# A hybrid attention layer on eight cores: a new order of work in the first two units, and two products and a rotation moved from GpSimd to VectorE

## The chip, the cores and the metric

The kernel runs on the 8 cores of one Trainium2 chip. Each core computes 128 of the 1024 output rows and exchanges nothing with the others. The metric is the device time of the slowest core in microseconds. Before the change it is 708.83 us, the median of 2 runs (706.25 to 711.41).

## The reference, cut to what matters

```python
h = concat([meta, x])                                   # 16 + 1024 rows, D_MODEL = 1024
hn = rmsnorm(h, norm_mix_g)
qa, ka, va, qb, kb, vb, ga, gb = split(hn @ w_in)       # 8 parts of 1024 columns
qa, ka = rope(qa), rope(ka)                             # 16 heads of 64, for the softmax branch
# branch A, per pair of heads: softmax(q k^T / 8, causal); a = p[0] - lam * p[1]; oa = a @ va
# branch B, per head, strictly causal, z = q k^T / 8 (stick breaking):
log_1m = log_sigmoid(-z); excl = reversed exclusive cumsum of log_1m
ob = exp(log_sigmoid(z) + excl) @ vb
merged = sigmoid(ga) * (rmsnorm(oa, subln_g) * (1 - lam_init) @ w_out_a) + sigmoid(gb) * (ob @ w_out_b)
h = h + merged @ w_out
h = h + square(relu(rmsnorm(h, norm_mlp_g) @ w_up)) @ w_down
return rmsnorm(h, norm_final_g)[16:]
```

## The kernel before, in words

Every core works out keys and values of all 1040 rows and queries of its own 128 rows. Attention runs in 8 units; a unit is two heads of branch A (A0, A1) and two of branch B (B0, B1). Each float32 operand is split into a high part in fp32r (ScalarE, a copy with a cast) and a low part (VectorE, the difference), and each product is three matmuls (low x high, high x low, high x high) over eight blocks of the inner dimension.

A unit has 16 products on TensorE: the queries (`P_Q`), three chunks of keys for A (`P_KA`) and three for B (`P_KB`), nine tiles of values (`P_V`). Each is done in two halves. Between them, at places that the tables `PE_FIRST`, `PE_SECOND` and `PE_LATER` give by product and half, stand the turn of the queries (`turn ... q`), the scores of the four heads, the turns of the probabilities in three groups per head (A, B0, B1), and their products with the values. The turns and values of unit 0's probabilities lie in unit 1's table (`w` is the unit before, `u` this one).

In unit 0 the rows are still being made. `norm_tiles` lists ten tiles: meta rows, eight tiles of `x`, and the core's own rows (`q`). For each, ScalarE squares and sums (L690), GpSimd makes the inverse root (L1324, L1326), VectorE scales (`scale`, L992), TensorE turns it (`turn_tokens`, L497), ScalarE copies the high part (`tokens_high`, L696) and VectorE subtracts for the low part (`tokens_low`, L999). `FIRST_PRODUCTS` is the order of the products of unit 0, `TURN_BEHIND` says behind which product a tile is turned, and `TOKENS_FOR` which tile's low part a product waits for.

The keys of A are rotated: ScalarE copies them out of PSUM (`copy_keys`, L730), SyncE's queue swaps halves of partitions by four transfers (`swap`, L444), VectorE multiplies with the cosine (`times_cos`, L1012), GpSimd with the sine (`times_sin`, L1331), VectorE adds (`add_sin`, L1018), then come the high copies and low parts (`keys_a_high` L737, `keys_a_low` L1025). The queries are rotated row-wise (`rotate_queries`, L391 to L397), on VectorE for unit 0 and on GpSimd for the others. The stick-breaking heads are: two sigmoids on ScalarE (L790, L792), a reversed running product on VectorE (`scan`, L1097), and a product of the two on GpSimd (`take`, L1337), before the turns of B0 and B1.

Weights come in slots of 512 KB through a ring of three raw buffers on SyncE's queue (`load_w`, L415). Each slot is split by ScalarE (`split`, L706) and VectorE (`split`, L1007). A load waits until VectorE has split the slot that was in its buffer. All these orders are written out by hand: each engine works through its own list and waits on semaphores, and everything behind a waiting instruction on that engine waits too.

After the units follow the gates and a last stage of dense products with 1 MB slots, in which the transfers are nearly always busy; the change does not touch it.

## Time and profile before

| what | value |
|---|---|
| median of 2 runs | 708.83 us (706.25 to 711.41) |
| the profiled execution | 707.93 us, span of its slowest core (5) 705.9 us |
| spans of the eight cores | 687.7 to 705.9 us |
| TensorE busy on core 5 | 676.1 us (96%) |
| VectorE, ScalarE, GpSimd busy | 503.7, 392.9, 106.8 us |
| granted TensorE clock, mean | 0.992 on the die of cores 0 to 3, 0.968 on the die of cores 4 to 7 |

The rows that follow are of core 5 where nothing else is said. Times count from the start of the span. A row of the timeline has the start, the duration, the engine, the line and the operation, output and inputs with their shapes, and, in brackets, how long the engine idled before it and what released it. Rows of TensorE overlap: a matmul's row runs until its end, while the next has begun.

### The profile page before, as it was taken

Reading aid. Unit: us, or ns where it says so; the run is one execution under the profiler, and the core shown is the slowest. Engines: PE = TensorE matmul, PEld = TensorE weight load, DVE = VectorE, ACT = ScalarE, POOL = GpSimd, SP = SyncE. Lnnn points to the kernel's source line nnn. Section 1 sums busy time; section 2 is a strip of 40 time slices with the busy share of each in tenths; the row PEclk is TensorE's granted clock in tenths of the full one; section 3 lists DMA queues with packets and bytes.
Section 4 is the critical chain, followed back from the end, with each engine's and each line's share of the span. In section 5 each row is a group of like instructions: output and inputs, shape, how many; then the busy total and the mean of one; then the engine's idle time right before and its main releaser. Section 6 shows DMA issues by size and latency. Waiting matters only on the chain.

```text
span 705.9 us, 11426 instructions; the slowest of 8 cores (687.7 to 705.9 us)
## 1 busy us (share of the span) xinstructions
PE 676.1 (96%) x4504; PEld 638.7 (90%) x4504; DVE 503.7 (71%) x714; ACT 392.9 (56%) x608; POOL 106.8 (15%) x104
## 2 busy tenths in 40 slices
PE   4998989999999999999999999999998999999995
PEld 3998889999999999999999999999996777888884
DVE  4868766766856776575677667567777899977882
ACT  5664725464545546454554545455467867766761
POOL 2220050023014103301410330141011100000000
PEclk9999999999999999999999999999999999888887
DMA  8834013012302311320221032023299899999930
GB/s 266 263 110 125 31 51 100 31 31 68 143 1 79 102 32 31 92 89 1 80 101 31 31 96 85 1 81 100 84 316 302 281 315 313 310 330 317 315 126 30
DMA packets 41269, 93.38 MB, mean 132 GB/s; under 512 B 4720, under 2 KB 18032, under 8 KB 39680
## 3 DMA queue, kind: packets, MB, share of 16 engines
q1 hardware_dynamic: 41216, 92.65, 41.5%
q8 instruction: 36, 0.59, 0.3%
q14 instruction: 17, 0.14, 0.1%
HBM read 87.85 MB, written 0.52 MB: 125 GB/s over the span
## 4 chain that ended last, share of the span: by engine, by line
PE 63%; issue 21%; DVE 5%; DMA 5%; SPq 2%; ACT 2%; POOL 1%; POOLq 0%; ACTq 0%; DVEq 0%
PE banks L573 8%; PE banks L572 8%; PE banks L574 8%; PE banks L552 7%; PE banks L551 7%; PE banks L553 7%; PE banks L630 3%; PE banks L653 2%; PE banks L611 2%; PE banks L612 2%; DMA w_raw<-in_w_units 2%; DMA rope<-rope 2%; DVE w_lo L1007 1%; SPq L415 1%; PE banks L649 1%
## 5 line engine op out<-in xcount | busy, mean ns | idle before, releaser
L572 PE MATMUL banks<-w_lo,hn_hi 128*128 128x256 f32 (+1 forms) x520 | 147.3, 283 | 0.0
L573 PE MATMUL banks<-w_hi,hn_lo 128*128 128x256 f32 (+1 forms) x520 | 146.8, 282 | 0.0
L574 PE MATMUL banks<-w_hi,hn_hi 128*128 128x256 f32 (+1 forms) x520 | 146.7, 282 | 0.0
L551 PE MATMUL banks<-hn_hi,w_lo 128*128 128x344 f32 (+1 forms) x384 | 125.6, 327 | 0.1
L552 PE MATMUL banks<-hn_lo,w_hi 128*128 128x344 f32 (+1 forms) x384 | 123.9, 323 | 0.0
L553 PE MATMUL banks<-hn_hi,w_hi 128*128 128x344 f32 (+1 forms) x384 | 123.4, 321 | 0.0
L574 PEld LDWEIGHTS banks<-w_hi,hn_hi 128*128 128x128 f32 (+1 forms) x520 | 97.5, 188 | 0.4
L572 PEld LDWEIGHTS banks<-w_lo,hn_hi 128*128 128x128 f32 (+1 forms) x520 | 97.2, 187 | 0.5
L573 PEld LDWEIGHTS banks<-w_hi,hn_lo 128*128 128x128 f32 (+1 forms) x520 | 97.3, 187 | 0.4
L1007 DVE TENSOR_TENSOR w_lo<-w_raw,w_hi 128x1024 fp32r<-128x1024 f32 x56 | 71.3, 1275 | 8.3 <-ACT w_hi L706 8.0
L1337 POOL TENSOR_TENSOR att<-att 128x1039 f32<-128x1039 f32 x16 | 33.3, 2079 | 268.7 <-DVE att L1097 268.7
L551 PEld LDWEIGHTS banks<-hn_hi,w_lo 128*128 128x128 f32 x384 | 72.8, 190 | 0.3 <-DVE hn_lo L999 0.3
L552 PEld LDWEIGHTS banks<-hn_lo,w_hi 128*128 128x128 f32 x384 | 72.8, 190 | 0.0
L553 PEld LDWEIGHTS banks<-hn_hi,w_hi 128*128 128x128 f32 x384 | 72.8, 190 | 0.0
L1048 DVE TENSOR_TENSOR v<-banks,v 128x256 fp32r<-128x256 f32 (+1 forms) x65 | 27.1, 417 | 55.6 <-ACT v L764 55.6
L764 ACT ACTIVATE v<-banks 128x256 fp32r<-128x256 f32 (+1 forms) x65 | 24.4, 376 | 69.7 <-PE banks L574 69.6
L706 ACT ACTIVATE w_hi<-w_raw 128x1024 fp32r<-128x1024 f32 x56 | 58.7, 1060 | 8.1 <-DMA w_raw<-in_w_units 7.7
L1057 DVE TENSOR_TENSOR at<-banks,at 128x384 fp32r<-128x384 f32 x72 | 39.9, 554 | 26.1 <-ACT at L777 25.5
L777 ACT ACTIVATE at<-banks 128x384 fp32r<-128x384 f32 x72 | 35.3, 491 | 39.9 <-PE banks L630 39.7
L1650 DVE TENSOR_TENSOR f_lo<-hn_raw,f_hi 128x2048 fp32r<-128x2048 f32 x21 | 48.1, 2288 | 6.8 <-ACT f_hi L1574 6.6
L1574 ACT ACTIVATE f_hi<-hn_raw 128x2048 fp32r<-128x2048 f32 x21 | 40.1, 1917 | 11.1 <-PE banks L1543 11.1
L1097 DVE TENSOR_TENSOR_SCAN att<-att,ones 128x1040 f32<-128x1040 f32 x16 | 37.3, 2329 | 12.6 <-ACT att L792 12.6
(238 smaller groups left out, 1475.9 us busy)
## 6 DMA issues: line engine op xcount, KB each, us to landing
hn_raw<-in_w_rows SPq DMA_DIRECT2D x31, 1024.0 KB, 12.0
w_raw<-in_w_units SPq DMA_DIRECT2D x58, 512.0 KB, 5.1
f_raw<-in_w_rows SPq DMA_DIRECT2D x10, 1024.0 KB, 12.6
att<-in_x SPq DMA_DIRECT2D x6, 512.0 KB, 11.7
rope<-rope SPq DMA_DIRECT2D x64, 43.0 KB, 1.9
first_raw<-in_w_rows SPq DMA_DIRECT2D x2, 1024.0 KB, 8.4
rope<-in_w_units SPq DMA_DIRECT2D x3, 512.0 KB, 5.6
mask<-in_w_units SPq DMA_DIRECT2D x3, 512.0 KB, 8.0
```

The source lines that it names most:

```text
L551: pe.matmul(out, lo(slot, k, P), x_hi, start=(k == 0), stop=False)
L552: pe.matmul(out, hi(slot, k, P), x_lo, start=False, stop=False)
L553: mm = pe.matmul(out, hi(slot, k, P), x_hi, start=False, stop=(k == KT - 1))
L572: pe.matmul(out, x_hi, lo(slot, k % 4, 2 * P), start=(k == 0), stop=False)
L573: pe.matmul(out, x_lo, hi(slot, k % 4, 2 * P), start=False, stop=False)
L574: mm = pe.matmul(out, x_hi, hi(slot, k % 4, 2 * P), start=False, stop=(k == KT - 1))
L706: act.activation(parts(n)[0], raw(n)[0], ACT.Copy).then_inc(w_hi_done, 1)
L1007: dve.tensor_tensor(parts(n)[1], raw(n)[0], parts(n)[0], ALU.subtract).then_inc(w_lo_done, 1)
L1057: dve.tensor_tensor(at[:, ring, 1, :], ps[:, T_BANK, 0:TILE_GROUP * P], at[:, ring, 0, :], ALU.subtract).then_inc(t_lo_done, 1)
L1097: dve.tensor_tensor_scan(r, r, ones[:, 0:1].broadcast_to([P, L]), 1.0, ALU.mult, ALU.mult).then_inc(scanned, 1)
L1574: act.activation(as_in(rows.place(n), high_part(n)), runs_of(rows.place(n)), ACT.Copy).then_inc(w_hi_done, 1)
L1650: dve.tensor_tensor(as_in(rows.place(n), low_part(n)), runs_of(rows.place(n)), as_in(rows.place(n), high_part(n)), ALU.subtract).then_inc( ...
```

## The change

It has five parts.

- The core's own rows become tile 8 of the ten and the last tile of `x` tile 9. The queries' product of unit 0 comes ahead of the last chunk of keys for A, their turn behind that chunk. Copies, splits and the rotation for them move up with it on ScalarE and VectorE.
- On SyncE's queue the mask and the seventh weight slot are issued behind the first swap instead of ahead of it. The mask has a semaphore of its own, awaited by VectorE ahead of the first `add_mask`.
- VectorE makes the two products `take` of unit 0 and the rotation of unit 1's queries; GpSimd makes them from unit 1 (`take`) and unit 2 (rotation) on.
- On VectorE the running product of B0 stands ahead of the split of unit 1's first key weights, the turned tiles' low parts ahead of the next splits.
- On ScalarE two splits of unit 1's weights move one or two places back.

```diff
-FIRST_PRODUCTS = [P_V, P_V + 1, P_V + 2, P_KA, P_KB, P_V + 3, P_KA + 1, P_KB + 1, P_KA + 2, P_Q, P_KB + 2, *range(P_V + 4, PRODUCTS)]
+FIRST_PRODUCTS = [P_V, P_V + 1, P_V + 2, P_KA, P_KB, P_V + 3, P_KA + 1, P_KB + 1, P_Q, P_KA + 2, P_KB + 2, *range(P_V + 4, PRODUCTS)]
 PE_FIRST = {
-    (6, 1): [("turn", "u", "q", 0)],
+    (3, 1): [("turn", "u", "q", 0)],
...
-TOKENS_FOR = {P_KA: 3, P_KB: 3, P_KA + 1: 6, P_KB + 1: 6, P_KA + 2: 8, P_KB + 2: 8, P_Q: KEY_TILES} | {P_V + t: t for t in range(KEY_TILES)}
+TOKENS_FOR = {P_KA: 3, P_KB: 3, P_KA + 1: 6, P_KB + 1: 6, P_Q: KEY_TILES - 1, P_KA + 2: KEY_TILES, P_KB + 2: KEY_TILES}
+TOKENS_FOR |= {P_V + t: t for t in range(KEY_TILES - 1)} | {PRODUCTS - 1: KEY_TILES}
...
-    norm_tiles = ["meta"] + list(range(SEQ // P)) + ["q"]
+    norm_tiles = ["meta"] + list(range(SEQ // P - 1)) + ["q", SEQ // P - 1]
...
+    def take(engine, u, head):
+
+        z, rest = SCORE_BUF[head], REST_BUF[head]
+        engine.wait_ge(scanned, 2 * u + (1 if head == "B0" else 2))
+        engine.tensor_tensor(att[:, z, 0:L - 1], att[:, z, 0:L - 1], att[:, rest, 1:L], ALU.mult).then_inc(taken, 1)
...
-        sp.wait_ge(n_turned, 2)
-        sp.dma_start(mask[:, :], a["mask"]).then_inc(tables, 16)
...
-        for n in range(EARLY, UNIT_SLOTS + 1):
+        for n in range(EARLY, UNIT_SLOTS):
             load_w(n)
         swap(0, 0)
+        sp.wait_ge(n_turned, 2)
+        sp.dma_start(mask[:, :], a["mask"]).then_inc(mask_loaded, 16)
+        load_w(UNIT_SLOTS)
         swap(0, 1)
...
                 values_high(0, 3)
+                split(S_FIRST_Q)
                 copy_keys(0, 1)
             elif n == 8:
+                split(S_FIRST_Q + 1)
                 keys_a_high(0, 0)
-                split(S_FIRST_Q)
-                split(S_FIRST_Q + 1)
             elif n == 9:
                 keys_b_high(0, 1)
+        copy_queries(0)
         keys_a_high(0, 1)
...
-        copy_keys(0, 2)
-        split(slot_no(1, S_Q))
-        copy_queries(0)
...
+        copy_keys(0, 2)
+        turned_high(0, "q", 0)
+        split(slot_no(1, S_Q))
         keys_b_high(0, 2)
-        turned_high(0, "q", 0)
         keys_a_high(0, 2)
...
         values_high(0, 8)
-        split(slot_no(1, S_KB))
         sigmoids(0, "B1")
         copy_queries(1)
         turned_high(0, "A", 0)
-        split(slot_no(1, S_V))
+        split(slot_no(1, S_KB))
...
+                split(S_FIRST_Q)
                 times_cos(0, 0)
                 add_sin(0, 0)
             elif n == 9:
+                split(S_FIRST_Q + 1)
                 keys_a_low(0, 0)
-                split(S_FIRST_Q)
-                split(S_FIRST_Q + 1)
...
+        dve.wait_ge(q_tables, 2 * 16)
+        rotate_queries(dve, 0)
         keys_a_low(0, 1)
...
+        turned_low(0, "q", 0)
         split(slot_no(1, S_Q))
-        dve.wait_ge(q_tables, 2 * 16)
-        rotate_queries(dve, 0)
         times_cos(0, 2)
         add_sin(0, 2)
         keys_b_low(0, 2)
-        turned_low(0, "q", 0)
         keys_a_low(0, 2)
...
         add_mask(0, "B1")
+        scan(0, "B0")
         split(slot_no(1, S_KA))
-        scan(0, "B0")
         values_low(0, 8)
-        split(slot_no(1, S_KB))
         turned_low(0, "A", 0)
-        split(slot_no(1, S_V))
+        take(dve, 0, "B0")
         turned_low(0, "A", 1)
         scan(0, "B1")
+        split(slot_no(1, S_KB))
         turned_low(0, "A", 2)
+        rotate_queries(dve, 1)
+        take(dve, 0, "B1")
+        split(slot_no(1, S_V))
         times_cos(1, 0)
         add_sin(1, 0)
+        turned_low(0, "B0", 0)
         split(slot_no(1, S_V + 1))
-        turned_low(0, "B0", 0)
...
-        take(0, "B0")
-        for u in range(1, UNITS + 1):
+        for c in range(len(K_CHUNKS)):
+            times_sin(1, c)
+        take(pool, 1, "B0")
+        for u in range(2, UNITS + 1):
```

How the rows of VectorE stand where the first key sum, own rows and last tile meet in unit 0 (`hq_lo` is the low part of own rows, `hn_lo` of a token tile, `ob` and `q_first` the split weights of the first queries), before:

```order
L1167 TENSOR_SCALAR o_gain<-o_gain 128x1
L1012 TENSOR_TENSOR rope<-rope,tables 128x352
L1018 TENSOR_TENSOR rope<-rope 128x352
L992 SCALAR_TENSOR_TENSOR att<-att,n_rstd,x_rows 128x1024
L999 TENSOR_TENSOR hn_lo<-banks,hn_hi 128x4x128 x2
L1025 TENSOR_TENSOR k_stack<-rope,k_stack 64x352 x2
L1007 TENSOR_TENSOR ob<-w_raw,ob 128x1024
L1007 TENSOR_TENSOR q_first<-w_raw,q_first 128x1024
L999 TENSOR_TENSOR hq_lo<-banks,hq_hi 128x512 x2
```

and with the change:

```order
L1175 TENSOR_SCALAR o_gain<-o_gain 128x1
L1015 TENSOR_TENSOR ob<-w_raw,ob 128x1024
L1020 TENSOR_TENSOR rope<-rope,tables 128x352
L1026 TENSOR_TENSOR rope<-rope 128x352
L1000 SCALAR_TENSOR_TENSOR att<-att,n_rstd,x_rows 128x1024
L1007 TENSOR_TENSOR hq_lo<-banks,hq_hi 128x512 x2
L1015 TENSOR_TENSOR q_first<-w_raw,q_first 128x1024
L1033 TENSOR_TENSOR k_stack<-rope,k_stack 64x352 x2
L1007 TENSOR_TENSOR hn_lo<-banks,hn_hi 128x4x128 x2
```

The own rows' low parts and the queries' splits have moved ahead of the last token tile's low parts.

VectorE again, from the last chunk of the fourth head's mask on, at the start of unit 1 (the row with `ones` is the running product `scan`, `w_lo` a split, `at` a turned group's low part), before:

```order
L1097 SCALAR_TENSOR_TENSOR att<-att,ones 128x1040
L1048 TENSOR_TENSOR v<-banks,v 128x4x64
L1007 TENSOR_TENSOR w_lo<-w_raw,w_hi 128x1024
L1057 TENSOR_TENSOR at<-banks,at 128x384
L1007 TENSOR_TENSOR w_lo<-w_raw,w_hi 128x1024
L1057 TENSOR_TENSOR at<-banks,at 128x384
L1097 SCALAR_TENSOR_TENSOR att<-att,ones 128x1040
L1057 TENSOR_TENSOR at<-banks,at 128x384
L1012 TENSOR_TENSOR rope<-rope,tables 128x352
```

and with the change:

```order
L1105 SCALAR_TENSOR_TENSOR att<-att,ones 128x1040
L1015 TENSOR_TENSOR w_lo<-w_raw,w_hi 128x1024
L1056 TENSOR_TENSOR v<-banks,v 128x4x64
L1065 TENSOR_TENSOR at<-banks,at 128x384
L404 TENSOR_TENSOR att<-att 128x1039
L1065 TENSOR_TENSOR at<-banks,at 128x384
L1105 SCALAR_TENSOR_TENSOR att<-att,ones 128x1040
L1015 TENSOR_TENSOR w_lo<-w_raw,w_hi 128x1024
L1065 TENSOR_TENSOR at<-banks,at 128x384
L392 TENSOR_TENSOR q_twice<-o_part,cos_q 128x2x64
```

Of the splits that stood ahead of the first two low parts, one (the first key weights, which before stood ahead of the first row shown) is left, now behind the running product; the row L404 is the product that GpSimd made before.

SyncE's queue, from the last small table on, before:

```order
L434 DMA lam_in<-in_lambda_k 128x64
L436 DMA mask<-in_mask 128x1041
L415 DMA w_raw<-in_w_units 128x1024 x3
L444 DMA rope<-rope 32x352 x4
L444 DMA rope<-rope 32x344 x4
```

and with the change:

```order
L441 DMA lam_in<-in_lambda_k 128x64
L422 DMA w_raw<-in_w_units 128x1024 x2
L449 DMA rope<-rope 32x352 x4
L455 DMA mask<-in_mask 128x1041
L422 DMA w_raw<-in_w_units 128x1024
L449 DMA rope<-rope 32x344 x4
```

The first swap stands behind two weight slots, and no longer behind the mask and a third.

## Rows read from the trace of the kernel before

**Rows 1.** The page: span, and busy time, share and instructions of each engine.

```profile
span 705.9 us, 11426 instructions; the slowest of 8 cores (687.7 to 705.9 us)
...
PE 676.1 (96%) x4504; PEld 638.7 (90%) x4504; DVE 503.7 (71%) x714; ACT 392.9 (56%) x608; POOL 106.8 (15%) x104
```

**Rows 2.** Stretches of TensorE: bounds, length, busy (matmuls), granted clock, DMA share, GB/s.

```profile
120.00:530.00 410.00, 409.87 (x3106) 1.00 0.24 74
```

**Rows 3.** Timeline of TensorE, 47 to 104 us.

```profile
48.16 1.09 PE L497 MATMUL banks<-ident,att 128*128 128x128 f32 x8 [0.74 <-DVE att L992]
...
54.04 0.39 PE L524 MATMUL banks<-ob,hq_hi 128*128 128x256 f32 x1 [0.63 <-DVE hq_lo L999]
...
56.98 0.32 PE L551 MATMUL banks<-hn_hi,w_lo 128*128 128x344 f32 x1
...
60.60 0.31 PE L553 MATMUL banks<-hn_hi,w_hi 128*128 128x344 f32 x1
61.29 0.66 PE L621 MATMUL banks<-ident,q_twice 128*128 128x128 f32 x4 [0.38 <-DVE q_twice L397]
...
65.43 0.43 PE L611 MATMUL banks<-k_stack,qt_lo 128*128 128x352 f32 x1 [0.63 <-DVE qt_lo L1054]
...
78.02 0.43 PE L611 MATMUL banks<-k_stack,qt_lo 128*128 128x352 f32 x1 [0.44 <-DVE att L1073]
...
85.01 0.49 PE L630 MATMUL banks<-ident,att 128*128 128x128 f32 x3
...
90.17 0.55 PE L630 MATMUL banks<-ident,att 128*128 128x128 f32 x3 [2.75 <-DVE at L1057]
...
103.29 0.66 PE L621 MATMUL banks<-ident,q_twice 128*128 128x128 f32 x4 [0.64 <-DVE at L1057]
```

**Rows 4.** Timeline of VectorE, 45 to 51 us.

```profile
45.02 0.53 DVE L1012 TENSOR_TENSOR rope<-rope,tables 128x352 f32<-128x352 f32 x1 [1.24 <-DMA rope<-rope]
...
46.83 1.28 DVE L992 SCALAR_TENSOR_TENSOR att<-att,n_rstd,x_rows 128x1024 f32<-128x1024 f32 x1
48.02 1.28 DVE L999 TENSOR_TENSOR hn_lo<-banks,hn_hi 128x512 fp32r<-128x512 f32 x2
49.34 1.05 DVE L1025 TENSOR_TENSOR k_stack<-rope,k_stack 64x352 fp32r<-64x352 f32 x2
```

**Rows 5.** SyncE's queue at 24 us, then the mask's time to landing.

```profile
23.92 4.03 SPq L436 DMA_DIRECT2D mask<-in_mask  x1
...
mask<-in_mask SPq DMA_DIRECT2D x1, 520.5 KB, 16.6
```

**Rows 6.** Timeline of VectorE: the first of the rotation's five instructions.

```profile
60.16 0.28 DVE L391 TENSOR_TENSOR q_twice<-o_part,cos_q 128x128 f32<-128x128 f32 x1
```

**Rows 7.** Timeline of VectorE, 68 to 100 us.

```profile
67.95 1.36 DVE L1073 SCALAR_TENSOR_TENSOR att<-banks,mask 128x352 f32<-128x352 f32 x3
...
82.94 1.22 DVE L1007 TENSOR_TENSOR w_lo<-w_raw,w_hi 128x1024 fp32r<-128x1024 f32 x1
84.08 2.32 DVE L1097 TENSOR_TENSOR_SCAN att<-att,ones 128x1040 f32<-128x1040 f32 x1
...
86.63 3.02 DVE L1007 TENSOR_TENSOR w_lo<-w_raw,w_hi 128x1024 fp32r<-128x1024 f32 x1
...
99.74 0.52 DVE L1012 TENSOR_TENSOR rope<-rope,tables 128x352 f32<-128x352 f32 x1 [3.36 <-DMA rope<-rope]
```

**Rows 8.** Timeline of GpSimd at 86.5 us.

```profile
86.54 2.03 POOL L1337 TENSOR_TENSOR att<-att 128x1039 f32<-128x1039 f32 x1 [23.51 <-DVE att L1097]
```

**Rows 9.** The stretch of TensorE from 91.3 us on core 5, then on core 3.

```profile
91.30:94.70 3.40, 3.40 (x14) 0.51 0.00 0
...
91.30:94.70 3.40, 3.40 (x26) 1.00 0.08 22
```

**Rows 10.** The stretch of TensorE from 602 us on core 5.

```profile
602.00:702.00 100.00, 96.34 (x384) 0.81 0.75 240
```

**Rows 11.** Span and mean granted clock of core 0.

```profile
core 0: 692.9 us, clock 0.990
```

More of the change, by code:

```diff
@@ L289, in stage_attend @@
     ident_zeroed, ident_made, zeroed = s.sem("ident_zeroed"), s.sem("ident_made"), s.sem("zeroed")
-    tables, q_tables, lam_loaded = s.sem("tables"), s.sem("q_tables"), s.sem("lam_loaded")
+    tables, q_tables, lam_loaded, mask_loaded = s.sem("tables"), s.sem("q_tables"), s.sem("lam_loaded"), s.sem("mask_loaded")
     lam_step, lam_exp = s.sem("lam_step"), s.sem("lam_exp")
@@ L894, in _ @@
         turned_high(0, "A", 2)
-        split(slot_no(1, S_V + 1))
+        split(slot_no(1, S_V))
         copy_keys(1, 1)
         turned_high(0, "B0", 0)
+        split(slot_no(1, S_V + 1))
         keys_a_high(1, 0)
@@ L1165, in _ @@
             elif n == 8:
-                dve.wait_ge(tables, 4 * 16)
+                dve.wait_ge(tables, 3 * 16)
                 dve.tensor_scalar(o_gain[:, :], o_gain[:, :], 1.0 - LAM_INIT, None, ALU.mult)
                 dve.wait_ge(zeroed, 4)
+                split(S_FIRST_Q)
                 times_cos(0, 0)
@@ L1199, in _ @@
         values_low(0, 4)
+        dve.wait_ge(mask_loaded, 16)
         add_mask(0, "A0")
@@ L1209, in _ @@
         add_mask(0, "B1")
+        scan(0, "B0")
         split(slot_no(1, S_KA))
-        scan(0, "B0")
         values_low(0, 8)
-        split(slot_no(1, S_KB))
         turned_low(0, "A", 0)
-        split(slot_no(1, S_V))
+        take(dve, 0, "B0")
         turned_low(0, "A", 1)
         scan(0, "B1")
+        split(slot_no(1, S_KB))
         turned_low(0, "A", 2)
+        rotate_queries(dve, 1)
+        take(dve, 0, "B1")
+        split(slot_no(1, S_V))
         times_cos(1, 0)
         add_sin(1, 0)
+        turned_low(0, "B0", 0)
         split(slot_no(1, S_V + 1))
-        turned_low(0, "B0", 0)
         keys_a_low(1, 0)
@@ L1331, in times_sin @@
             pool.tensor_tensor(rope[:, 2 + j % 2, 0:n], rope[:, 2 + j % 2, 0:n], sin[:, k0:k0 + n], ALU.mult).then_inc(sin_done, 1)
-        def take(u, head):
-            z, rest = SCORE_BUF[head], REST_BUF[head]
-            pool.wait_ge(scanned, 2 * u + (1 if head == "B0" else 2))
-            pool.tensor_tensor(att[:, z, 0:L - 1], att[:, z, 0:L - 1], att[:, rest, 1:L], ALU.mult).then_inc(taken, 1)
         pool.memset(ident[:, :], 0.0).then_inc(ident_zeroed, 1)
@@ L1345, in _ @@
             rstd(n)
-        pool.wait_ge(tables, 4 * 16)
+        pool.wait_ge(tables, 3 * 16)
         for c in range(len(K_CHUNKS)):
@@ L1349, in _ @@
         pool.wait_ge(q_tables, 2 * 16)
-        take(0, "B0")
-        for u in range(1, UNITS + 1):
+        for c in range(len(K_CHUNKS)):
+            times_sin(1, c)
+        take(pool, 1, "B0")
+        for u in range(2, UNITS + 1):
             if u < UNITS:
                 rotate_queries(pool, u)
-            take(u - 1, "B1")
+            take(pool, u - 1, "B1")
             if u < UNITS:
@@ L1357, in _ @@
                     times_sin(u, c)
-                take(u, "B0")
+                take(pool, u, "B0")
     return gate_done, gate_copied, masked, o_squared, t_lo_done
```

## The prediction

> **What bounds the kernel now.** I read the page first, then the spans and clocks of all cores, then TensorE's waits from 0 to 110 us, and last VectorE, GpSimd and the queues around each wait. The page shows a kernel bound by TensorE: 676.1 us busy of 705.9 [rows 1]. So the only question for each edit is whether TensorE gets work earlier. From 120 to 530 us it is busy 409.87 of 410 us [rows 2]: nothing can be won there, and nothing is given back there unless a buffer comes late. The change touches only what lies ahead of that, so I list TensorE's idle times there [rows 3]: 0.74, 0.63, 0.38 and 0.63 us in the first unit, 0.44 us at the fourth head's scores, 2.75 us ahead of the second group of turned probabilities, 0.64 us ahead of the second unit's turned queries. The sum is 6.2 us, and with what such waits bring along it is the most that the change can give.
>
> **First unit.** From the transpose at 48.16 us, less its 0.74 us of idle, to the scores at 65.43 us there are 18.0 us. TensorE's own work in it is one token tile (0.8 us; the rest of its row's 1.09 lies under the next matmul), two products of keys (24 matmuls each, from 56.98 to 60.60 us: 0.157 us apart), the queries and one product of values (24 each, from 54.04 to 56.98: 0.12 us apart) and four transposes (0.4 us): 14.5 us. So 3.5 us are lost: the four idle times make 2.4, the remainder is the wait of the last keys for their low parts behind the transpose and a slower first matmul after each wait.
>
> I place VectorE's rows [rows 4] in the new order (two low parts of a token tile are 1.28 us or 1.2 from start to start, two of keys 1.05). The normalization at 46.83 us stands behind a product and a sum that waited 1.24 us for the swapped keys to land and then for GpSimd's product. The swap was issued behind the mask, whose issue held SyncE's queue for 4.03 us [rows 5]. The change puts the swap ahead of the mask; it still lies behind two weight slots, so I estimate the landing 2 us earlier (bounds: not at all, and the 4.03 us). VectorE fills the time with the first split for the queries (1.2 us, as the split of [rows 7]). The normalization of the last tile then starts near 46.0 instead of 46.83 us, and TensorE's transpose finds it done at 47.3 us: the 0.74 us go. VectorE goes on: the own rows' low parts 47.2 to 48.4, second query split to 49.5, key parts (1.05) to 50.6, the last tile's low parts to 51.8. TensorE ends the transposes at 48.1, waits 0.3, runs the queries to 51.3, waits 0.5 for the last tile, and runs the keys (3.8) to 55.75. The queries come out of PSUM beside that. VectorE still has a low part of keys (1.05), a product and a sum (0.5 each) and the four lambda steps (0.9) before the rotation (five instructions like the row of 0.28 us [rows 6], 0.2 from start to start: 1.1 us with the wait among them): from 51.8 that is 55.9 us, so TensorE waits 0.2 us. Last keys and values follow without a wait to 63.05 us. The turned queries' low part, which TensorE awaited for 0.63 us, now comes at 57.9 us, behind no split. What ends last is the third chunk of keys: swap behind the copy at 56.2, landed at 60.0, product and sum to 61.8, two casts to 62.8, low parts to 63.9 us, where TensorE is at 63.7. Scores begin at 63.05 instead of 65.43: **2.4 us gained**. The mask is added later, at 65.4 us, and its transfer of 16.6 us [rows 5], issued behind the swap near 37 us, ends at 54; 11 us are left, and to move it costs nothing.
>
> From the first masked scores at 67.95 us a chain alternates between VectorE and ScalarE up to the fourth head. Its order is unchanged, and VectorE reaches it 2.5 us earlier (65.45), so the chain and TensorE behind it move together: the 0.44 us stay, and TensorE turns the first group at 82.6 instead of 85.01 us.
>
> **Second unit's start.** Before, VectorE runs split (1.22), scan (2.32), values, a split of 3.02 us and only then the low part on which TensorE waited [rows 7]. The 3.02 us row begins 0.09 us behind GpSimd's product of 2.03 us [rows 8]; its like takes 1.22 us. So 1.8 us of it is a stop beside GpSimd. A rule bears on that: the Trainium skill, page "SBUF — State Buffer", section on the shared port pair, says that VectorE with two inputs in SBUF and GpSimd reading SBUF exclude each other for whole instructions. The trace agrees to 0.1 us (2.03 - 0.09 + 1.22 = 3.16 against 3.02).
>
> Now, with VectorE's clock of events 2.45 us earlier: mask of the fourth head to 80.5, scan to 82.75, split of the first keys to 83.9, values to 84.25, first low part to 84.75. The scan has moved in front of that split, and TensorE wants the split weights at 82.85 us: **a new wait of 1.15 us**, with 0.1 for the restart. In return the second turned group, which TensorE reaches 1.95 us later at 85.9, is free since 84.8: the 2.75 us and 0.2 for the restart go. Net 1.7 us. VectorE's own product is unseen before. Its bounds are 1.22 us (two inputs in SBUF, 1024 wide, the split) and GpSimd's 2.03 us. I take 1.3, as it is the split's form on 1039 elements. It lies from 84.8 to 86.1 us, while TensorE is in the keys; at 2.03 us it would end at 86.8 and delay the second low part by 0.1, which no one awaits. Then second low part to 87.25, second scan to 89.6, split to 90.75, third low part to 91.3, rotation to 92.4, second product to 93.7, split to 94.85, product and sum of the keys to 95.85, turned group of the third head to 96.4 us. TensorE wants this at 91.75 (third low part) and at 96.5 (turned queries), against 103.29 before: 0.64 us of waiting shrink to almost nothing. The added work on VectorE is 2 x 1.3 + 1.1 = 3.7 us, less the 1.8 us of stop; the cover is the 5 us that it idled between 94.2 (end of the second scan) and the row at 99.74. Without that cover each us would be a us of TensorE's.
>
> The row at 86.63 us speaks against the change as well. GpSimd's product for the keys (with the sine) now falls at 93.6 us beside VectorE's split from 93.7 us, and both read SBUF. If the second blocks as at 86.63 us, the key sum and with it the third head's low part come 0.3 to 1.2 us later, and TensorE waits. I take 0.3 us back. By the rule of the Trainium skill's page just named the second of the two waits for the whole of the first: it would be 1.2 us, and the sum 0.9 us less.
>
> **The clock.** From 91.3 to 94.7 us core 5 was granted 0.51 of the clock and finished 14 matmuls where core 3 finished 26 at 1.00 [rows 9]; that is the 1.2 GHz level, right behind the 2.75 us of idle. Half of 3.4 us is 1.7; 12 keys' matmuls at 0.29 instead of 0.16 us make 1.6. With no wait over 1.2 us left there, I expect no such stretch: **1.6 us gained** on the cores that had it. The span of core 3, which had none, is no bound for the slowest.
>
> **Sum**, against the profiled execution (span 705.9, time 707.93 us): 2.4 + 1.7 + 0.6 - 0.3 + 1.6 = 6.0 us by 110 us. Later, from 602 us on, core 5 is at 0.81 of the clock [rows 10]. From there to its end core 5 needs 104 us, and core 0, whose mean clock is 0.990, 91 us [rows 11]. If that lower clock sets in at the same moment, 6 us of work pass ahead of it and save 6 x 13 / 91 = 0.9 us. Together 6.9: **701.0 us**. The median of the runs shown, 708.83, is 0.9 us above the profiled execution; I leave the forecast at 701, 1.1% below it.
>
> **Rivals.** *Only the second unit pays:* the swap does not land earlier, or the second wait chain of the first unit takes all back. For it: two weight slots are still ahead of the swap. Against: the mask alone held the queue 4.03 us. It gives 701.0 + 2.4 = 703.4. *The sequence does not do what it says:* a drop of the clock at 83 us instead of 91 and GpSimd's block of 1.2 us give back 1.7 + 0.9 us: 703.6, and 706 with the first. I count both as one case. *Slower:* denser matmuls early bring the 0.81 clock forward. Each us of it costs 0.14 us (13 of 91), so 6 us of gain are gone when it begins 43 us earlier, at 559 us; at 500 us the time is 707.93 - 6.0 + 102 x 0.14 = 716 us, slower. For it: this stretch is dearer than all that the change can win. Against: the 410 us of full occupancy before it were at clock 1.00 and are unchanged. *That lower clock is absent:* the slowest core is then like core 0, 692.9 us long, which had the drop at 90 us as well: 692.9 + 2.0 - 6.0 = 689 us.
>
> **How the numbers follow.** My forecast 0.62 (698 to 704, from the bounds: product on VectorE, landing, block). Smaller gain 0.17 (703 to 707). Slower 0.07. Lower clock absent 0.14 (687 to 691). The range 692 to 707 holds the first two, 0.79; the rest is left out on both sides. Two per cent is 14.2 us, about what a measurement of this kernel can tell from no change: below 694.7 lies only the last case, 0.13; above 723 us almost nothing, 0.02; within 0.85.
>
> **What would show it.** In the changed profile: no idle time of TensorE over 0.6 us between 47 and 66 us; the scores at about 63 us; a wait of about 1.1 us on the low part of weights near 83 us; no row of 3 us among VectorE's splits; VectorE's own product at 1.3 us; the turned queries at about 97 us; no stretch at 0.5 clock near 90 us; the 0.81 stretch beginning at 602 us. The prediction is wrong if VectorE's order makes TensorE wait anew for more than 2 us in all, or if the lower clock sets in at another time.

## The result, and the profile of the changed kernel

| | before | changed |
|---|---|---|
| median of all runs beside each other | 708.54 us (42 runs) | 705.09 us (43 runs) |
| the profiled execution | 707.93 us | 705.27 us |
| span of the slowest core | 705.9 us (core 5) | 703.5 us (core 6) |
| core 5 | 705.9 us | 698.3 us |

The ratio is 0.9961, with a 95% interval of 0.9943 to 0.9979: the change saves 1.5 to 4.0 us, most likely some 2.8 us, where 6.9 us were forecast. The time lies in the stated range and the direction is right. The interval does not reach 1, so the gain is real, though far below two per cent and less than half of the forecast one. Only executions in the faster of two states enter the ratio, and the profiled execution of the kernel before is in the slower one (the second die's cores took 703.1 us, the first's 691.5, medians, at a lower granted clock), so the gain is read from the ratio and not from the two spans.

The page of the changed kernel, against [rows 1]: its span, and each engine's busy time, share and instructions.

```profile
span 703.5 us, 11427 instructions; the slowest of 8 cores (687.2 to 703.5 us)
...
PE 677.0 (96%) x4504; PEld 641.1 (91%) x4504; DVE 504.5 (72%) x721; ACT 393.2 (56%) x608; POOL 98.4 (14%) x97
```

Seven instructions and their 8.4 us have left GpSimd, and VectorE has seven more for 0.8 us of busy time: the added products were nearly paid by the stops that went. TensorE's timeline, core 5, 47 to 99 us, against [rows 3]:

```profile
47.49 1.06 PE L505 MATMUL banks<-ident,att 128*128 128x128 f32 x8
...
52.19 0.42 PE L559 MATMUL banks<-hn_hi,w_lo 128*128 128x344 f32 x1 [0.45 <-DVE hn_lo L1007]
...
63.34 0.33 PE L619 MATMUL banks<-k_stack,qt_lo 128*128 128x352 f32 x1
...
65.13 0.42 PE L619 MATMUL banks<-k_stack,qt_lo 128*128 128x344 f32 x1 [0.98 <-DVE k_stack L1033]
...
83.77 0.49 PE L638 MATMUL banks<-ident,att 128*128 128x128 f32 x3
85.27 0.40 PE L559 MATMUL banks<-hn_hi,w_lo 128*128 128x352 f32 x1 [1.02 <-DVE w_lo L1015]
...
98.32 0.66 PE L629 MATMUL banks<-ident,q_twice 128*128 128x128 f32 x4 [0.20 <-DVE at L1065]
```

Of the idle times of [rows 3], 0.74, 0.63, 0.38, 0.63 and 2.75 us are gone, 0.64 has become 0.20, and the 0.44 us at the fourth head's scores stay. Three are new: 0.45 us for the last token tile, 0.98 us on the third chunk of keys in the middle of the first scores, and 1.02 us on the split of the second unit's first keys, 2.45 us in all. The queries of the second unit are turned at 98.32 instead of 103.29 us, 4.97 us earlier where the sum had 6.0.

Core 5 was the wrong core to take for all. The same point before was 99.80 to 103.29 us on the eight cores, and it is 97.93 to 99.61 us now; core 5 won most of all, core 3 won 1.70. Two differences separate core 5 from core 3 in the kernel before: the wait of 0.74 us at 48.16 us [rows 3], and the half clock at 91.3 us [rows 9]. TensorE's timeline of core 3 before:

```profile
47.46 1.04 PE L497 MATMUL banks<-ident,att 128*128 128x128 f32 x8
...
64.32 0.43 PE L611 MATMUL banks<-k_stack,qt_lo 128*128 128x352 f32 x1 [0.61 <-DVE qt_lo L1054]
...
65.39 0.43 PE L611 MATMUL banks<-k_stack,qt_lo 128*128 128x344 f32 x1 [0.17 <-DVE k_stack L1025]
...
83.90 0.49 PE L630 MATMUL banks<-ident,att 128*128 128x128 f32 x3
89.07 0.55 PE L630 MATMUL banks<-ident,att 128*128 128x128 f32 x3 [2.75 <-DVE at L1057]
...
100.03 0.66 PE L621 MATMUL banks<-ident,q_twice 128*128 128x128 f32 x4
```

and of core 3 changed:

```profile
62.96 0.33 PE L619 MATMUL banks<-k_stack,qt_lo 128*128 128x352 f32 x1
...
65.14 0.43 PE L619 MATMUL banks<-k_stack,qt_lo 128*128 128x344 f32 x1 [1.37 <-DVE k_stack L1033]
...
83.78 0.49 PE L638 MATMUL banks<-ident,att 128*128 128x128 f32 x3
87.29 0.49 PE L638 MATMUL banks<-ident,att 128*128 128x128 f32 x3
...
98.33 0.66 PE L629 MATMUL banks<-ident,q_twice 128*128 128x128 f32 x4
```

On core 3 the scores begin 1.36 us earlier, but their third chunk begins 0.25 us earlier and the first turned group 0.12 us earlier. There was no late tile to repair on this core. The whole gain lies between the turned groups at 84 us and the turned queries.

The clock, against [rows 9, 10]; columns as in [rows 2], core 5 of the changed kernel:

```profile
88.00:95.00 7.00, 7.00 (x52) 1.00 0.20 40
602.00:698.00 96.00, 88.73 (x352) 0.80 0.73 230
```

The half clock behind the second unit's start is gone from all eight cores (before, five had it). The stretch at 0.81 is still there, and core 6, the slowest now, has it from 557 us on:

```profile
557.00:698.00 141.00, 137.90 (x553) 0.81 0.82 261
```

### The profile page after: what moved, and what is told of

Same layout as the page of the kernel before. It is cut to its first block, busy times and chain, and to the rows that moved or that the text cites. A ratio compares the mean times of both kernels' runs of the same rounds, so it can differ in the third digit from the quotient of the medians.

```text
span 703.5 us, 11427 instructions; the slowest of 8 cores (687.2 to 703.5 us)
## 1 busy us (share of the span) xinstructions
PE 677.0 (96%) x4504; PEld 641.1 (91%) x4504; DVE 504.5 (72%) x721; ACT 393.2 (56%) x608; POOL 98.4 (14%) x97
## 4 chain that ended last, share of the span: by engine, by line
PE 64%; issue 22%; DVE 6%; DMA 3%; ACT 2%; POOL 1%; SPq 0%; POOLq 0%; ACTq 0%; DVEq 0%
PE banks L581 8%; PE banks L580 8%; PE banks L582 8%; PE banks L559 8%; PE banks L560 8%; PE banks L561 8%; PE banks L638 3%; PE banks L661 2%; PE banks L619 2%; PE banks L620 2%; DMA w_raw<-in_w_units 1%; DVE w_lo L1015 1%; DMA mask<-in_w_units 1%; PE banks L505 1%; PE banks L577 1%
## 5 line engine op out<-in xcount | busy, mean ns | idle before, releaser
L1015 DVE TENSOR_TENSOR w_lo<-w_raw,w_hi 128x1024 fp32r<-128x1024 f32 x56 | 69.4, 1241 | 6.5 <-ACT w_hi L714 5.9
L404 POOL TENSOR_TENSOR att<-att 128x1039 f32<-128x1039 f32 x14 | 29.3, 2090 | 245.4 <-DVE att L1105 245.4
```

What stands on the lines that cost most here:

```text
L1015: dve.tensor_tensor(parts(n)[1], raw(n)[0], parts(n)[0], ALU.subtract).then_inc(w_lo_done, 1)
```

## The experiments

Each run gives a ratio to the kernel before on the same chip, with its 95% interval. Beside it stands a stretch that the 0.81 clock does not reach (but for cores 4 and 5 of *both*): from the transpose of the ninth token tile (at about 43 us) on, the median of the eight cores, in us, read from TensorE's and VectorE's timelines. "Mask" is the first `add_mask`, "turned A0" the first turned group, "queries" the second unit's turned queries.

| kernel | mask | turned A0 | queries | turned A0 to queries | ratio |
|---|---|---|---|---|---|
| before | 24.06 | 41.13 | 58.55 | 17.45 | 1 |
| changed | 24.18 | 41.25 | 55.86 | 14.56 | 0.9961 (0.9943 to 0.9979) |
| first_unit_only | 24.19 | 41.27 | 57.47 | 16.16 | 0.9999 (0.9986 to 1.0012) |
| second_unit_only | 23.94 | 41.00 | 55.55 | 14.55 | 0.9965 (0.9953 to 0.9978) |
| products_only | 24.30 | 41.35 | 55.72 | 14.36 | 0.9964 (0.9951 to 0.9977) |
| products_on_gpsimd | 24.15 | 41.21 | 55.56 | 14.26 | 0.9913 (0.9722 to 1.0104) |
| split_first | 24.22 | 41.29 | 54.60 | 13.32 | 0.9949 (0.9931 to 0.9967) |
| mask_first | 22.57 | 40.10 | 54.21 | 14.10 | 0.9948 (0.9929 to 0.9967) |
| both | 22.47 | 40.23 | 53.52 | 13.29 | 0.9896 (0.9803 to 0.9989) |
| both_again | 22.36 | 39.89 | 53.17 | 13.28 | 0.9930 (0.9917 to 0.9942) |
| both_on_gpsimd | 22.43 | 39.97 | 53.30 | 13.33 | 0.9928 (0.9912 to 0.9943) |
| both_without_first_unit | 22.79 | 40.33 | 53.61 | 13.29 | 0.9934 (0.9922 to 0.9946) |
| swap_two_queues | 24.13 | 41.20 | 55.76 | 14.56 | 0.9759 (0.9696 to 0.9822) |

The 0.81 stretch is not the same for every group of runs that shared a chip: in two groups the kernel before takes 695.7 and 695.9 us and hardly an execution has such a stretch, in one it takes 707.0 us and some cores have it. The ratios of that group set executions with the 0.81 stretch against others without it, so of its four kernels (changed_again, products_on_gpsimd, swap_two_queues, both) only the stretches of the table are used.

**Which half of the change pays.** *first_unit_only* is the changed kernel with the second unit's part taken back (orders of ScalarE and VectorE, the two products and the rotation); *second_unit_only* is the kernel before with that part alone.

```diff
 # first_unit_only, on the changed kernel: VectorE and GpSimd as before in the second unit
-        take(dve, 0, "B0")
...
-        rotate_queries(dve, 1)
-        take(dve, 0, "B1")
...
 # second_unit_only, on the kernel before: these lines added, FIRST_PRODUCTS, norm_tiles and swap as before
+        take(dve, 0, "B0")
```

> Only the edits of the first unit and of SyncE's queue; the second unit as before. Theory A (the third chunk of the first unit's keys now ends last, so that what comes earlier ahead of it is lost there): the first score starts near 63 us, but the third chunk of that score at 65.1 us as before, the first turned group at 83.7 us on most cores, the 3 us split and the wait of 2.8 us remain; time 0 to 1.3 us below before (the latter only through cores whose swap landed late), ratio 0.998 to 1.000. Theory B (the 2.4 us of the prediction are won in the first unit and lost later): first turned group at 82.6 us on all cores, ratio 0.996 to 0.997.

> Only the edits at the start of the second unit (products and rotation on VectorE, order of splits and low parts); the first unit and SyncE's queue as before. Theory A: nearly the whole gain is here: the turned queries of the second unit come 14.5 us behind the first turned group instead of 16.1 (18 with the clock drop), no stretch of half clock near 90 us, time 2 to 3.4 us below before, ratio 0.995 to 0.997. Theory B: half of it or less, ratio 0.998 or above.

Measured: 0.9999 and 0.9965. In time that is 0.1 us (0.8 lost to 1.0 won) and 2.4 us (1.5 to 3.3): the first unit's edits carry nothing that can be measured, and the second unit's carry all but a rest that the intervals do not show. TensorE on core 3 of first_unit_only still shows the long wait, on a clock that stayed up:

```profile
90.28 0.55 PE L638 MATMUL banks<-ident,att 128*128 128x128 f32 x3 [2.74 <-DVE at L1065]
```

On its cores 1 and 5 the half clock came, and the stretch from the first turned group to the queries took 18.7 and 17.7 us instead of 16.2. So 1.6 us of the second unit's gain (16.2 to 14.6) are waits, and on cores that drop 1.3 to 2.6 us more are the clock.

**The new wait in the second unit.** *split_first* puts the first key split back ahead of the running product.

```diff
         add_mask(0, "B1")
-        scan(0, "B0")
         split(slot_no(1, S_KA))
+        scan(0, "B0")
```

> The changed kernel with VectorE's split of the second unit's first key weights ahead of the running product of the third head again. Theory A (the new wait of 1.0 us on this split comes from the order alone, and what stands behind the pair of instructions ends at the same time either way): the wait is gone, the first low part of turned probabilities is still in time, turned queries 1.0 us nearer to the first turned group (13.5 us), time 1 us below the changed kernel, ratio to before 0.994 to 0.995. Rival: the running product and the product behind it come late and the wait returns on the turned groups, ratio as of the changed kernel, 0.996.

Measured: 13.32 us against 14.56, so 1.24 us; the ratio is 0.9949 (0.9965 for second_unit_only in the same group, with overlapping intervals). TensorE on core 3 shows no wait from the first turned group to the queries:

```profile
83.74 0.49 PE L638 MATMUL banks<-ident,att 128*128 128x128 f32 x3
85.99 0.51 PE L638 MATMUL banks<-ident,att 128*128 128x128 f32 x3
...
97.05 0.66 PE L629 MATMUL banks<-ident,q_twice 128*128 128x128 f32 x4
```

The new order of the scan had taken back 1.2 us of what the rest won. Nothing is paid for the scan's delay.

**The mask behind the last keys.** VectorE of the changed kernel, core 5, from the swap's landing to the first mask:

```profile
61.08 0.52 DVE L1020 TENSOR_TENSOR rope<-rope,tables 128x344 f32<-128x344 f32 x1 [1.37 <-DMA rope<-rope]
62.42 0.52 DVE L1026 TENSOR_TENSOR rope<-rope 128x344 f32<-128x344 f32 x1 [0.82 <-POOL rope L1343]
62.97 1.04 DVE L1033 TENSOR_TENSOR k_stack<-banks,k_stack 64x344 fp32r<-64x344 f32 x2
64.04 1.04 DVE L1033 TENSOR_TENSOR k_stack<-rope,k_stack 64x344 fp32r<-64x344 f32 x2
65.11 1.23 DVE L1015 TENSOR_TENSOR w_lo<-w_raw,w_hi 128x1024 fp32r<-128x1024 f32 x1
...
66.71 1.36 DVE L1081 SCALAR_TENSOR_TENSOR att<-banks,mask 128x352 f32<-128x352 f32 x3
```

The keys' low parts are done at 65.1 us, yet the mask starts at 66.71, behind a split and a copy of values. *mask_first* lets the mask pass them.

```diff
+        add_mask(0, "A0")
+        row_max(0, 0)
         split(slot_no(1, S_Q + 1))
         values_low(0, 4)
-        add_mask(0, "A0")
-        row_max(0, 0)
```

> The changed kernel with VectorE's masking and maximum of the first head ahead of the split of the second unit's second query slot and of the fifth value tile's low part, which then lie in its idle time behind the maximum. Theory A (the chain from the first mask to the fourth head's scores sets when TensorE gets on, and it starts late through the third key chunk and the split behind it): masks start at about 65.4 us instead of 66.7, everything to the first turned group 1.0 to 1.3 us earlier (82.6 us), time 1.0 to 1.3 us below the changed kernel, ratio to before 0.994 to 0.995. Rival (TensorE itself is the bound in this stretch): masks earlier, first turned group at 83.7 as before, ratio 0.996.

Measured: the mask 1.6 us earlier (24.18 to 22.57), the first turned group 1.15, the queries 1.65, the ratio 0.9948. The split that now comes later is awaited by no one. On core 3 the mask stands right behind the low parts (timeline of VectorE):

```profile
65.04 1.03 DVE L1033 TENSOR_TENSOR k_stack<-rope,k_stack 64x344 fp32r<-64x344 f32 x2
66.11 1.37 DVE L1081 SCALAR_TENSOR_TENSOR att<-banks,mask 128x352 f32<-128x352 f32 x3
```

What sets the mask's time is a chain on VectorE: the landing of the swap, the low parts, then the split and the values. The change moved TensorE's side and left that chain where it was.

**Products or order.** Two theories explain the second unit's gain: VectorE makes the products and so GpSimd no longer stops its split (theory 1), or the turned tiles' low parts now come ahead of the splits and nothing else matters (theory 2). *products_only* is the kernel before with the products and the rotation on VectorE and its orders otherwise as before; *products_on_gpsimd* is the changed kernel with them back on GpSimd.

```diff
 # products_only, on the kernel before
         turned_low(0, "A", 0)
+        take(dve, 0, "B0")
...
         turned_low(0, "A", 2)
+        rotate_queries(dve, 1)
+        take(dve, 0, "B1")
 # products_on_gpsimd, on the changed kernel: the same three lines removed from VectorE, and
+        take(pool, 0, "B0")
+        for u in range(1, UNITS + 1):
```

> The kernel before with nothing changed but that VectorE makes the first unit's two products and the rotation of the second unit's queries; all orders of splits and low parts as before. The run with the products on GpSimd and the new order had the whole gain of the second unit (14.3 us from the first turned group to the turned queries). Theory C (two cures for one wait: the low part came late because a split with GpSimd's stop of 1.8 us stood ahead of it; either the stop or the split may go): the split takes 1.2 us, the low part comes at about 88 us, TensorE waits 1.0 us instead of 2.8, no clock drop, 14.5 to 15.3 us from the first turned group to the turned queries, ratio to before 0.996 to 0.998. Rival (only the order counts): the wait stays above 2 us, 16 us, ratio 1.000.

> The changed kernel with the two products of unit 0 and the rotation of unit 1 on GpSimd again, all orders as changed. Theory A (of the second unit's gain the order of the low parts ahead of the splits makes a part, the move to VectorE the other, since GpSimd's product stops VectorE's next instruction with two inputs in SBUF, and GpSimd delivers the rotation late): the first low part comes before GpSimd's product is over or just behind it, at most 1.5 us later than in the changed kernel; the turned queries wait for the rotation, which GpSimd ends 2 to 4 us later than VectorE did, so 2 us more than in the changed kernel, ratio 0.997 to 1.000. Rival (the order alone makes the gain, and GpSimd is as good): turned queries 14.6 us behind the first turned group, ratio 0.996.

Measured: 14.36 and 14.26 us, each at least as good as the whole change's 14.56. In this stretch either cure alone brings what both bring together, so neither theory holds alone. In time this is shown for VectorE's products (0.9964); the ratio of products_on_gpsimd is too wide, and the run further down with the products on GpSimd (both_on_gpsimd) stands in for it. With the old order and VectorE's products (products_only, VectorE, core 3) the split that had taken 3.02 us [rows 7] takes 1.21, and TensorE's wait shrinks to 0.97 us:

```profile
85.84 1.21 DVE L1013 TENSOR_TENSOR w_lo<-w_raw,w_hi 128x1024 fp32r<-128x1024 f32 x1
86.97 0.55 DVE L1063 TENSOR_TENSOR at<-banks,at 128x384 fp32r<-128x384 f32 x1
```

For products_on_gpsimd I had written that the rotation would be late on GpSimd. It was not, and the expectation missed. GpSimd's timeline, core 3:

```profile
84.07 2.86 POOL L404 TENSOR_TENSOR att<-att 128x1039 f32<-128x1039 f32 x1 [21.79 <-DVE att L1105]
86.89 0.45 POOL L392 TENSOR_TENSOR q_twice<-o_part,cos_q 128x128 f32<-128x128 f32 x1
...
88.40 0.46 POOL L398 TENSOR_TENSOR q_twice<-q_twice,o_part 128x128 f32<-128x128 f32 x1
```

and VectorE's there:

```profile
83.84 1.20 DVE L1015 TENSOR_TENSOR w_lo<-w_raw,w_hi 128x1024 fp32r<-128x1024 f32 x1
...
92.55 2.58 DVE L1015 TENSOR_TENSOR w_lo<-w_raw,w_hi 128x1024 fp32r<-128x1024 f32 x1
```

The stop still happens. In these rows it hits the engine that comes second: GpSimd's product of 2.03 us [rows 8] takes 2.86 when it begins 0.23 us behind VectorE's split, and VectorE's split of 1.2 us takes 2.58 beside GpSimd's second product (91.12 to 94.04 us). Only the place has moved: nobody waits for GpSimd at 84 us, nor for that split at 92 us.

**Both reorderings together.** *both* is the changed kernel with the diffs of split_first and mask_first; *both_again* is the same program in a group without the 0.81 stretch; *both_on_gpsimd* has besides the products and the rotation on GpSimd; *both_without_first_unit* is second_unit_only with the two diffs.

> The changed kernel with both earlier variants: the split of the first key weights ahead of the running product, and the first head's mask and maximum ahead of the query split. Theory A: the two gains lie in different places and add up: 1.4 us from the masks and 1.0 us from the split, turned queries at 95.9 us where they were at 98.3, ratio to before 0.992 to 0.994. Rival: with masks earlier by 1.4 us the split of the key weights is late again (ScalarE's part of it waits for the weights that the last values use), so that only 1.2 us in all are won over the changed kernel, 0.995.

> The variant with all edits of the change and both reorderings once more, beside the two that take parts of it back: ratio to before 0.992 to 0.994 by all theories; 22.5, 40.1 and 13.3 us for the three stretches.

> The variant with the split ahead of the running product and the mask ahead of the query split, and with the products and the rotation on GpSimd again. Theory C (the new order alone takes the low parts off GpSimd's stop, and the move to VectorE is then 0.3 us dearer): 13.0 to 13.3 us from the first turned group to the turned queries (13.3 with the products on VectorE), time as that variant or 0.3 us below, ratio to before 0.991 to 0.994. Rival: with the split of the first keys standing ahead of the running product, GpSimd's product stops the low parts, 14 us or more, ratio 0.994 or above.

> The same two reorderings (mask and maximum ahead of the query split, key split ahead of the running product) with the second unit's edits, but without the edits of the first unit and of SyncE's queue. Theory A (the third key chunk is ready 22.5 us behind the ninth token tile's transpose with or without the first unit's edits, and all that follows hangs on it): first mask 22.5 us behind that transpose, first turned group at 40.1, ratio as of the variant with all edits, 0.992 to 0.994. Rival (the first unit's edits pay once the mask is free of the split): masks 1 us later than in that variant (23.5 us), ratio 0.0015 higher.

Measured: 0.9930 (both_again), 0.9928 (both_on_gpsimd) and 0.9934 (both_without_first_unit), which their intervals do not tell apart. They beat the kernel before: 691.15 us against 695.87 in that group, 4.7 us or 0.7%. The changed kernel did not run there; its interval (0.9943 to 0.9979) lies just above that of both_again (0.9917 to 0.9942), and the stretch to the queries is 2.3 to 2.7 us shorter than with the change as it was made. Alone the two reorderings shorten that stretch by 1.26 and 1.65 us, 2.9 in sum; together they give 0.2 to 0.6 us less than the sum. In mask_first the wait for the split on core 3 is 0.58 us instead of 1.02, so part of that wait goes with either. Placing the products on either engine makes no difference, and the first unit's edits, even with the mask moved, bring 0.4 us of the stretch (22.8 to 22.4) and nothing in the ratio. VectorE in both_again, core 3, with no row between low parts and mask:

```profile
64.05 1.04 DVE L1033 TENSOR_TENSOR k_stack<-rope,k_stack 64x344 fp32r<-64x344 f32 x2
65.12 1.37 DVE L1081 SCALAR_TENSOR_TENSOR att<-banks,mask 128x352 f32<-128x352 f32 x3
```

**The landing of the third swap.** In *swap_two_queues* ScalarE's queue issues two of its four transfers.

```diff
-            for q in range(4):
+            for q in range(2 if j == 2 else 4):
...
+        act.wait_ge(ka_copied, 3)
+        for q in (2, 3):
+            act.dma_start(rope[o:o + 32, 2, ...], rope[i:i + 32, 0, ...]).then_inc(swapped[0], 16)
```

> The changed kernel with two of the four transfers of the third key swap issued by ScalarE's queue instead of SyncE's. Theory A (the third key chunk ends last; SyncE needs 2.37 us to issue the four): the landing comes 1.0 to 1.2 us earlier, third chunk of the first score at 64.0 us, masks at 65.5 us, first turned group 1.1 us earlier, ratio to before 0.994 to 0.995, 1 us below the changed kernel. Rival (the transfers or the casts of ScalarE bound it, or ScalarE's own issue delays the turned queries): nothing gained or up to 1 us lost.

Measured: nothing in the median (24.13 against 24.18), so theory A missed. The landing itself did come earlier on six of the eight cores: GpSimd's product with the sine, which waits for it, begins 3.9 to 4.4 us behind the start of ScalarE's copy there, where the changed kernel has 4.9 to 5.3. On cores 0 and 2 it still needed 5.3 us (VectorE's timeline of core 0):

```profile
61.51 0.52 DVE L1024 TENSOR_TENSOR rope<-rope,tables 128x344 f32<-128x344 f32 x1 [0.53 <-DMA rope<-rope]
```

Where it came earlier, GpSimd's product fell beside VectorE's work, and the stop took most of it back: the split took 1.93 and 1.97 us instead of 1.23 on cores 4 and 6, the product with the cosine 1.24 or 1.25 instead of 0.52 on the other four. GpSimd's and VectorE's rows of core 4:

```profile
60.62 0.94 POOL L1347 TENSOR_TENSOR rope<-rope,tables 128x344 f32<-128x344 f32 x1 [12.41 <-DMA rope<-rope]
60.70 1.93 DVE L1019 TENSOR_TENSOR w_lo<-w_raw,w_hi 128x1024 fp32r<-128x1024 f32 x1 [0.18 <-ACT w_hi L714]
```

Only cores 3 and 7 have the mask earlier, by 0.5 us (23.67 and 23.65). The two issues cost ScalarE 1.3 us on core 3. *changed_again* is the changed kernel once more, beside these:

> The changed kernel itself, beside its variants on one chip. Theory A: 0.996 of before, third key chunk of the first score at 65.1 us, first masks at 66.6 us, turned queries of the second unit 14.6 us behind the first turned group.

Its stretches repeat those of the first profile to 0.1 us (24.17, 41.24, 55.92).

## Why the prediction was off

**First unit, forecast 2.4 us: this term failed.** Measured on core 5 it was 1.24 us (85.01 to 83.77) and in the ratio of first_unit_only nothing. Its steps were right up to the scores: the last tile's normalization starts at 46.12 us (46.0 forecast), the scores at 63.34 (63.05), TensorE waits 0.45 us for the last tile (0.5). The step that failed is the sentence on the third chunk of keys. It had the swap landed at 60.0 us, 3.8 us behind the copy, and the low parts done at 63.9, "where TensorE is at 63.7". The chunk was copied at 56.26 us as forecast, but landed at 61.08, 4.8 us behind, and the low parts ended near 65.1 us. The estimate of 3.8 us was below what the kernel before shows for the same transfer (57.51 to 61.72 us on core 5: 4.2), and the change made it longer still. ScalarE's copy and VectorE's first row on the landed keys, core 3, before:

```profile
56.41 0.46 ACT L730 ACTIVATE rope<-banks 128x344 f32<-128x344 f32 x1
...
60.62 0.52 DVE L1012 TENSOR_TENSOR rope<-rope,tables 128x344 f32<-128x344 f32 x1 [0.47 <-DMA rope<-rope]
```

and changed:

```profile
55.89 0.46 ACT L738 ACTIVATE rope<-banks 128x344 f32<-128x344 f32 x1 [0.22 <-PE banks L561]
...
61.09 0.52 DVE L1020 TENSOR_TENSOR rope<-rope,tables 128x344 f32<-128x344 f32 x1 [1.75 <-DMA rope<-rope]
```

The copy comes 0.52 us earlier and the landing 0.47 us later. It is so in every profile: 4.2 to 4.5 us from copy to landing on all cores of the four kernels without the first unit's edits, and 4.6 to 5.6 us in the kernels with them (swap_two_queues aside), but for the two cores of *both* at the 0.81 clock (4.2). What makes these transfers slower is open: SyncE's queue needed 3.2 to 3.4 us for the four issues on six cores of the changed kernel, 2.4 before, but on cores 0 and 5 it still needed 2.4 us and they landed late too. The copy itself stood behind ScalarE's casts before; now it waits for TensorE, whose product of these keys comes behind that of the queries. With the turned queries' low part (0.69 us) out of VectorE's way, the third chunk begins at 65.14 us on core 3 where it began at 65.39: the gain ahead of it is lost in the waits for it, and the waits of 0.38 and 0.63 us around the queries [rows 3] had covered this second chain. I had also left a split and a copy of values between those low parts and the mask, so the scores that begin 2.1 us earlier on core 5 bring the mask 1.24 us forward.

**The profiled core as the typical one.** A third of that term is a wait of 0.74 us which two of eight cores had (5 and 7, where the products on the first swapped keys had to wait until 45.0 us; core 1 waited until 44.6, the others until 43.0 us or less). The slowest core's row is a true row, but a change that repairs what only the slowest cores suffer is worth no more than the distance to the next core. One look at core 3's row at 47.46 us would have told it. On core 5 the sum as a whole even came out, 7.6 us (705.9 to 698.3) where 6.9 were forecast, but by other terms: 1.24 us for 2.4, 3.73 for 3.6, and 2.6 us behind the turned queries (602.6 to 600.0) for 0.9. The last is luck: before, cores 4 to 7 took 599.7 to 602.8 us for that same work at the same clock.

**Second unit, forecast 1.7 + 0.6 - 0.3 = 2.0 us, measured 1.6 us where the clock stayed up** (16.16 to 14.56). The mechanisms held: the 2.75 us wait gone, a new wait of 1.02 us for the split (1.15 forecast), 0.20 us ahead of the queries, VectorE's product at 1.23 us (1.3 taken):

```profile
85.84 1.23 DVE L404 TENSOR_TENSOR att<-att 128x1039 f32<-128x1039 f32 x1
...
95.91 1.27 DVE L1020 TENSOR_TENSOR rope<-rope,tables 128x352 f32<-128x352 f32 x1
```

(VectorE, core 5.) The second row is the block that was feared: 1.27 us for an instruction of 0.52, beside GpSimd's product with the sine (94.75 us, 2.04 us long where it took 1.28 before), 0.75 us lost, of which 0.2 reached TensorE. I had put the block on the split ahead of it; it fell on the row behind. By the rule quoted in the prediction, of the Trainium skill's page "SBUF — State Buffer", section "Summary: rules for kernel authors", the second instruction waits for the first to end. The trace agrees to 0.14 us: GpSimd's product in products_on_gpsimd would end its wait with the split at 85.04 us, 0.97 us after its start, and 0.97 + 2.03 makes 3.00 against 2.86.

**The clock, forecast 1.6 us on cores that had the drop.** Cores with one 3.4 us drop took 17.4 to 18.3 us from first turned group to queries, cores without 16.2: 1.3 to 2.1 us. The drop went with the wait, on all cores. With the same wait it came on five cores of the kernel before and on two of first_unit_only, so which cores it takes differs from one execution to another. On core 5 second unit and clock together gave 3.73 us (18.28 to 14.55) where 3.6 were forecast. Three cores had no drop before and could win nothing by it.

**The tail, forecast 0.9 us: neither its onset nor its price held.** The lower clock was taken to set in at 602 us whatever comes ahead of it. In the changed kernel's profile it sets in at 598 to 599 us on cores 0, 1, 4 and 5, at 557 us on 6 and 7, and not on 2 and 3; in the kernel before at 602 us on 4 to 7 alone. The price of 13 us in 91 was too high, as it counted in the 2.1 us by which core 5 was already behind core 0 at the turned queries (103.29 and 101.15 us): from there to the end core 5 took 602.6 us before and core 0, without the stretch, 591.7, which makes 10.9 us. With the stretch core 0 took 602.7 in the changed kernel. Core 6 wins 1.9 us up to the queries and has the clock 45 us earlier, and its span grew by 3.0 (700.5 to 703.5), so these 45 us cost 4.9 us, 0.11 each.

The rival "slower by an earlier lower clock" names what core 6 shows, but other executions speak against the change as its cause. On the chip of *both*, a pair's mean clock was below 0.962, as on core 6, in 18 of 92 pairs with the kernel before and in 13 of 152 with the changed kernel and its three variants; below 0.985, where any stretch puts it, in 38 of 92 and in 57 of 152. In *both* cores 4 and 5 had it near 21 us already. The onset differs between executions of one kernel, and what sets it off stays open.

In time, on a chip without the 0.81 stretch, the first unit gave nothing for 2.4 us, and the second unit with the clock 2.4 us for 3.6; that is nearly all of the 2.8 us measured. The prediction named two signs of being wrong, new waits of more than 2 us in all and another onset of the lower clock, and both came (2.45 us, and 557 and 598 us).

Nothing was given back before the gates: from the second unit's turned queries to the first product of the gates every kernel took 418.7 to 419.7 us on every core, but for the two cores of *both* at the 0.81 clock.

## What to carry to other kernels

A wait ahead of an engine is often the cover of a second chain that ends at nearly the same time. Before a wait is priced, follow every input of the next steps to its own end, transfers included, and take their landing times from rows of the same transfer, not from an estimate; and read them again when the transfer has moved, as here it took 0.9 us longer in its new place. Read the same stretch on two cores, the slowest and the fastest: what only the slowest has is worth the distance to the next. And when an order is changed to remove one wait, look at the instruction that moved back: here one scan placed ahead of one split took back 1.2 us, and a mask left behind a split and a copy cost 1.6 us.

## What the runs showed of the hardware

- The stop between VectorE and GpSimd weighs most on short GpSimd operations: the five instructions of the rotation (four rows) took 2.0 us in products_on_gpsimd, where VectorE mostly waited (0.45 to 0.59 us a row), and 5.9 us in the kernel before, beside VectorE's work (0.45 to 2.47 us a row). GpSimd's timeline of the kernel before, core 5:

```profile
88.52 1.44 POOL L391 TENSOR_TENSOR q_twice<-o_part,cos_q 128x128 f32<-128x128 f32 x1
...
92.00 2.47 POOL L397 TENSOR_TENSOR q_twice<-q_twice,o_part 128x128 f32<-128x128 f32 x1
```

- The 0.81 clock comes and goes by pairs of cores (0 and 1, 2 and 3, 4 and 5, 6 and 7), not by dies: in the changed kernel cores 0 and 1 have it from 599 us on and 2 and 3 do not, on the same die. It is so in all 45 executions of the changed kernel: the two cores of a pair never differ by more than 0.012 in their mean clock. In these profiles it lasts 95 to 101 us, 141 on the pair that began at 557, and 159 on the pair of *both* that began at 21. Core 0, then core 3, from 602 us:

```profile
602.00:698.00 96.00, 91.13 (x363) 0.81 0.75 237
...
602.00:698.00 96.00, 77.63 (x353) 0.97 0.74 231
```

- Four transfers of 32 partitions in a row cost SyncE's queue 2.37 us on core 5, and landed 4.8 us after the start of ScalarE's copy (56.26 to 61.08) where the kernel before had 4.2 (57.51 to 61.72). The median of the eight cores went from 4.2 to 5.1 us, with the same four transfers; on cores 3 and 5 the queue had issued nothing for the 6.6 us before them.
